# A contraction's input waits cut into quarters, sums taken in by halves, and a gather in two banks

## The chip, the cores and the metric

The kernel runs on one core of a Trainium2 chip. The metric is the device time of one execution in microseconds; the time before is the median of three runs. A profile of one execution goes with it: every instruction of the engines (TensorE is PE, its weight load PEld, VectorE is DVE, ScalarE is ACT, GpSimd is POOL, the queue that issues most transfers SP), every transfer, and the clock that was granted to TensorE.

## The reference, cut to what matters

The input has 256 rows of 1024 in float32. Two blocks follow each other, each of two layers. In the first block a layer is a mixer (convolutions in layer 0, attention in layer 1), a residual with layer norm, and a mixture of 32 experts; in the second block a layer is attention, attention to a memory, and a wide MLP.

```python
def conv_mixers(x, w_in, conv_a, conv_b_w, conv_b_bias, norm_b_g, norm_b_b, w_out):
    u = jnp.einsum("bsd,de->bse", x, w_in)
    ...
    return jnp.einsum("bse,ed->bsd", jnp.concatenate([y_a, y_b], axis=-1), w_out)

x = layer_norm(DEEPNORM_ALPHA * x + mix, ln_mix_g[layer], ln_mix_b[layer])
ffn = hierarchical_moe(x, ...)      # two of 32 experts for each row: silu(gate) * up, then down

def squared_relu_mlp(n, w1, w2):    # w1: 1024 x 4096, w2: 4096 x 1024
    return jnp.square(jax.nn.relu(n @ w1)) @ w2
```

## The kernel before

All activations stay on the chip; the work of the kernel is to bring 573 MB of weights in and multiply. The five engines run separate programs that meet at semaphores. `me.wait(sem)` waits for the next count of a semaphore that the engine hasn't yet asked for, and `me.wait(sem, k)` for k counts further; `me.link(ins)` makes an engine wait for its own instruction; `me.barrier()` is where TensorE, ScalarE and VectorE meet.

**Dense products.** A weight tile is 256 x 512, one transfer on the SP queue into `raw`. ScalarE rounds it to `w_hi` (line 1101), VectorE subtracts to get the remainder `w_lo` (line 1426), and the two stand in a ring of six buffers. TensorE makes three products for each piece, so that the sum is nearly that of float32. The helper `mm` (line 634) issues all of its matmuls, so nearly all of them have that line. TensorE counts each used tile in `w_used`, and that frees its buffers. `cols_pair` makes a 512-wide piece of a product, channels on partitions, in two of the PSUM banks 0 to 3. `wide` makes a whole product of 256 x 1024 in the banks 4 to 7: for each of two halves of the columns (`nb`), over all tiles of the contraction, 12 matmuls of 512 columns a tile.

**The MLP** of the second block (two layers) runs in two parts, `f` = 0 and 1, each over half of the 4096 channels. Four `cols_pair` make four quarters of the hidden rows. For each, ScalarE takes the ReLU out of PSUM, squares it and rounds it to `fh` (line 1106), and VectorE subtracts to get `fl` (line 2070) and counts `fh_done`. Then `wide` contracts fh and fl with 16 tiles of w2, eight for each half of the columns; it begins with a wait for all four counts:

```python
for nb in range(FF // 2 // TW):
    cols_pair(TW)
me.wait(fh_done, FF // 2 // TW)
wide(fh, fl, FF // 2 // P, first=f == 0, final=f == 1)
```

**The first output projection** (layer 0 of the first block) is written out by itself. The sums of the two column halves lie in banks 0, 1 and 2, 3. The order of the tiles is: columns 0 then 1 over the first half of the contraction, columns 0 then 1 over the second, two tiles each. VectorE then waits until every tile is used, and for each half of the columns adds x times a factor to the sums (line 1577) and takes statistics (line 1458). A barrier follows. Behind it POOL issues the router's small loads `rw` and `rbias` (lines 608 to 611), VectorE and ScalarE finish the layer norm, TensorE turns the rows, ScalarE forms xT, and TensorE makes the router's logits.

**The expert loops** (one in each layer of the first block) go over 32 experts, four in a round. Ahead of each, SP fills a ring of 24 tiles; inside, SP loads two tiles whenever two have been used. The rows of four experts are gathered by matmuls with `pick`: `gather(range(0, 4))` and `gather(range(4, 8))` make 16 matmuls each into the same bank, GATHERED, and VectorE copies it to `xe` after each (`take_xe`, line 1693). Ahead of the loop these two halves have nothing beside them; inside the loop they lie beside other work. Bank 3, TURN, is used inside the loop by `turn_hs`.

Of the kernel before, what the change touches and what calls it, by code (L numbers as in the profile page):

```python
# [28 lines left out]
P = 128  # L29
D = 1024  # L30
KT = D // P
# [27 lines left out]
FF = 4096  # L59
# [6 lines left out]
TW = 512  # L66
# [89 lines left out]
def build(nc, a, out):  # L156
# [22 lines left out]
    with ctx:  # L179
# [6 lines left out]
        PS = ctx.enter_context(nc.psum_tensor("PS", [P, 8, 512], F32))  # L186
# [10 lines left out]
        x = sb("x", [P, NH2, D])  # L197
# [67 lines left out]
        rT, fh, fl = scoped([("rT", [P, 2, 1024], F32), ("fh", [P, FF // P // 2, T], F32R), ("fl", [P, FF // P // 2, T], F32R)])  # L265
# [6 lines left out]
        w_used = sem("w_used")  # L272
# [41 lines left out]
        xe_ready = sem("xe_ready")  # L314
# [25 lines left out]
        sq_in, fh_done = sem("sq_in"), sem("fh_done")  # L340
# [287 lines left out]
        def _(pe):  # L628
            me = Engine(pe, pe_link, pe_stage, STAGES)
# [3 lines left out]
            def mm(outp, lhsT, rhs, start, stop):  # L633
                return pe.matmul(outp, lhsT, rhs, start=start, stop=stop, skip_group_check=True)  # L634

            def tile(width_only=None):

                d = me.d
                if me.fresh:
                    me.wait(turn_ready)  # L640
                    me.fresh -= 1
                pe.wait_ge(lo_ready, d + 1)
                me.n += 1
                me.d += 1
                return tile_view(w_hi, d % CNV, d), tile_view(w_lo, d % CNV, d)
# [41 lines left out]
                            last = mm(o, wl[:, k, ch], ah[:, kt, :], False, stop)  # L687
                    last.then_inc(w_used, 1)

            def wide(actsh, actsl, kts, first=True, final=True):  # L690

                for nb in range(2):
                    for kg in range(0, kts, TK):
                        wh, wl = tile()
                        for half in range(NH2):
                            tok = slice(half * P, half * P + P)
                            for k in range(TK):
                                kt = kg + k
                                last = three(PS[:, 4 + 2 * nb + half, :], actsh[:, kt, tok], actsl[:, kt, tok], wh[:, k, :], wl[:, k, :],
                                             first and kt == 0, final and kt == kts - 1)  # L700
                        last.then_inc(w_used, 1)
# [27 lines left out]
            for i, (blk, j) in enumerate(PE_TAPS):  # L729
                first = i == 0 or PE_TAPS[i - 1][0] != blk  # L730
                stop = i + 1 == len(PE_TAPS) or PE_TAPS[i + 1][0] != blk
                last = mm(PS[:, 4 + blk, 0:T], diag[:, i, :], pb[:, blk, j:j + T], first, stop)
# [4 lines left out]
            for blk in range(4):  # L737
                last = mm(PS[:, 4, 0:T], ones[:, :], gb[:, blk, :], blk == 0, blk == 3)
            last.then_inc(chan_mean, 1)
            me.wait(sq_ready)  # L740
            for blk in range(4):
                last = mm(PS[:, 5, 0:T], ones[:, :], tc[:, blk, :], blk == 0, blk == 3)
            last.then_inc(chan_mean, 1)
            me.wait(ya_split)
            for part, kgs in enumerate(OUT_GROUPS):
                if part == 1:
                    me.wait(mix_split)
                for nb in range(2):
                    bank = 2 * nb
                    for kg in kgs:  # L750
                        wh, wl = tile()
                        for half in range(NH2):
                            tok = slice(half * P, half * P + P)
                            for k in range(TK):
                                kt = kg * TK + k
                                last = three(PS[:, bank + half, :], ah[:, kt, tok], al[:, kt, tok], wh[:, k, :], wl[:, k, :], kt == 0, kt == KT - 1)
# [3 lines left out]
            def router_and_experts(layer):  # L760
# [3 lines left out]
                for kt in range(KT):  # L764
                    if kt % 2 == 0:
                        me.wait(xT_ready)
                    for half in range(NH2):
                        last = mm(PS[:, 0, half * 64:half * 64 + NR], xT[:, kt, half * P:half * P + P], rw[:, kt, :],
                                  kt == 0 and half == 0, kt == KT - 1)
# [13 lines left out]

                GU, GATHERED, DOWN, TURN = 0, 1, 2, 3

                def gather(kts):

                    for k in kts:
                        for half in range(NH2):
                            last = mm(PS[:, GATHERED, (k % 4) * P:(k % 4 + 1) * P], x[:, half, k::KT],  # L790
                                      pick[:, half, :, :].rearrange("p j c -> p (j c)"), half == 0, half == 1)
                    last.then_inc(picked, 1)

# [41 lines left out]
                me.wait(pick_ready)  # L835
                me.wait(back_ready)
                gather(range(0, 4))
                me.wait(xe_ready)
                gather(range(4, 8))
                n0 = me.n  # L840
                with pe.Fori(0, NE // QUAD) as e:
                    me.enter(e, {xe_ready.name: 2, pick_ready.name: 1, share_built.name: QUAD, ye_ready.name: QUAD, back_ready.name: QUAD,
# [107 lines left out]
            for layer in range(DEPTH):  # L950
# [12 lines left out]
                for rows in (qrow, krow):  # L963
                    me.wait(rows_ready)
                    for b in range(3):
                        for h in (2 * b, 2 * b + 1):
                            for half in range(NH2):
                                last = pe.transpose(PS[0:MLA_QK, 4 + b, (h % 2) * T + half * P:(h % 2) * T + half * P + P],  # L968
                                                    rows[:, half, h * MLA_QK:(h + 1) * MLA_QK], ident[:, :])
# [42 lines left out]
                for b in range(4):  # L1012
                    for kt in (2 * b, 2 * b + 1):
                        for half in range(NH2):
                            c = (kt % 2) * T + half * P
                            last = pe.transpose(PS[:, 4 + b, c:c + P], memx[:, half, kt * P:(kt + 1) * P], ident[:, :])
                    last.then_inc(mem_turned, 1)
                for step in range(N_MAPS + 3):
# [9 lines left out]
                    if 2 <= step <= N_MAPS + 1:  # L1028
                        me.wait(prob_ready)
                        i = step - 2  # L1030
                        for c in range(3):
                            last = pe.transpose(PS[:, 2 + i % 2, c * P:(c + 1) * P], sc[:, i % 3, c * P:(c + 1) * P], ident[:, :])  # L1032
# [19 lines left out]
                for step in range(CROSS_H + 1):  # L1052
                    if step < CROSS_H:
# [3 lines left out]
                        for half in range(NH2):  # L1057
                            for q in range(2):
                                last = mm(PS[:, h % 2, half * T:(half + 1) * T], cqT[:, 2 * h + q, half * P:half * P + P], ckT[:, 2 * h + q, :], q == 0, q == 1)
                        last.then_inc(x_scored, 1)  # L1060
                    if step >= 1:
                        h = step - 1
                        me.wait(x_prob)
                        for m in range(2):
                            for half in range(NH2):
                                last = pe.transpose(PS[:, 2 + h % 2, m * T + half * P:m * T + half * P + P],
                                                    csc[:, h % 2, half * T + m * P:half * T + m * P + P], ident[:, :])
                        last.then_inc(x_turned, 1)
                        me.wait(x_copied)
                        for q in range(2):  # L1070
                            for m in range(2):
                                c = h * CROSS_HD + q * P
                                last = mm(PS[:, 4 + h, q * T:(q + 1) * T], cv[:, m, c:c + P], cpT[:, h % 2, m * T:(m + 1) * T], m == 0, m == 1)
# [7 lines left out]
                for f in range(2):  # L1081
                    for nb in range(FF // 2 // TW):
                        cols_pair(TW)
                    me.wait(fh_done, FF // 2 // TW)
                    wide(fh, fl, FF // 2 // P, first=f == 0, final=f == 1)

# [332 lines left out]
        def _(dve):  # L1421
# [7 lines left out]
            me = Engine(dve, dve_link, dve_stage, STAGES, split_tile)  # L1429
# [90 lines left out]
            tt_copy = dve.tensor_copy  # L1520
# [17 lines left out]
            for j in range(CONV_B):  # L1538
                for c in mine:
                    w = colB[:, 4 * j + c:4 * j + c + 1]  # L1540
                    if j == 0:
                        last = ts(gb[:, c, :], pb[:, c, 0:T], w, colA[:, ROW_BIAS + c:ROW_BIAS + c + 1], ALU.mult, ALU.add)
                    else:
                        last = stt(out=gb[:, c, :], in0=pb[:, c, j:j + T], scalar=w, in1=gb[:, c, :], op0=ALU.mult, op1=ALU.add)  # L1544
# [11 lines left out]
            for blk in range(4):  # L1556
                last = stt(out=gb[:, blk, :], in0=PS[:, 4, 0:T], scalar=-1.0 / 512, in1=gb[:, blk, :], op0=ALU.mult, op1=ALU.add)
# [9 lines left out]
            for blk in range(4):  # L1567
                last = tt(gb[:, blk, :], gb[:, blk, :], tc[:, 2, :], ALU.mult)
# [2 lines left out]
            tt(al[:, 4:8, :], gb[:, :, :], ah[:, 4:8, :], ALU.subtract).then_inc(mix_split, 1)  # L1571
            for nb in range(2):
                me.wide_half(KG, False)
            me.e.wait_ge(w_used, me.n)
            for nb in range(2):
                for half in range(NH2):
                    last = stt(out=x[:, half, nb * TW:(nb + 1) * TW], in0=x[:, half, nb * TW:(nb + 1) * TW], scalar=ALPHA,
                               in1=PS[:, 2 * nb + half, :], op0=ALU.mult, op1=ALU.add)
                me.link(last)
                last = piece_stats(nb)  # L1580
# [3 lines left out]
            def router_and_experts(layer):  # L1584
# [83 lines left out]
                GATHERED, DOWN, TURN = 1, 2, 3  # L1668
# [18 lines left out]
                    me.wait(share_turned)  # L1687
                    tt_copy(back[:, j, :], PS[:, DOWN, 0:T]).then_inc(back_ready, 1)  # L1688

                def take_xe(part):  # L1690

                    me.wait(picked)
                    tt_copy(xe[:, 4 * part:4 * part + 4, :, :].rearrange("p k j c -> p (k j c)"), PS[:, GATHERED, :]).then_inc(xe_ready, 1)

                def gated():

# [2 lines left out]

                build_pick(lambda j: slice(j, j + 1))  # L1700
                take_xe(0)
                take_xe(1)
                n0 = me.n
                with dve.Fori(0, NE // QUAD) as e:
                    me.enter(e, {picked.name: 2, share_turned.name: QUAD, silu_done.name: QUAD})
# [14 lines left out]
                for nb in range(2):  # L1720
                    for half in range(NH2):
                        last = stt(out=x[:, half, nb * TW:(nb + 1) * TW], in0=x[:, half, nb * TW:(nb + 1) * TW], scalar=ALPHA,
                                   in1=PS[:, 4 + 2 * nb + half, :], op0=ALU.mult, op1=ALU.add)
# [3 lines left out]
                with dve.If(more > 0):  # L1727
                    dve.drain().then_inc(o["mm"], 1)
                    dve.drain().then_inc(o["add"], 1)
                    with dve.Fori(0, NE) as e:  # L1730
                        for half in range(NH2):
# [6 lines left out]
                            for nb in range(2):  # L1738
                                last = tt(x[:, half, nb * TW:(nb + 1) * TW], x[:, half, nb * TW:(nb + 1) * TW], PS[:, nb, :], ALU.add)
# [6 lines left out]
            for c in range(2):  # L1746
                last = piece_stats(c)
# [74 lines left out]
            for c in range(2):  # L1822
                last = piece_stats(c)
# [3 lines left out]
            for half in range(NH2):  # L1827
                last = stt(out=x[:, half, :], in0=x[:, half, :], scalar=stat[:, 88 + 2 * half:89 + 2 * half], in1=lnp[:, 0, :],
                           op0=ALU.subtract, op1=ALU.mult)
# [13 lines left out]
            for half in range(NH2):  # L1843
                last = ts(ang[:, half, :], inv_freq[:, :], posq[:, half:half + 1], None, ALU.mult)
# [16 lines left out]
            for l in range(DEPTH):  # L1861
                for j in range(2):
                    c = 32 + 2 * l + j
# [14 lines left out]
            for layer in range(DEPTH):  # L1878
# [25 lines left out]
                for half in range(NH2):  # L1904
                    ts(cq[:, half, 0:QR], cq[:, half, 0:QR], stat[:, 104 + half:105 + half], None, ALU.mult)
                    last = ts(cq[:, half, QR:QR + KVR], cq[:, half, QR:QR + KVR], stat[:, 106 + half:107 + half], None, ALU.mult)
                last.then_inc(rows_ready, 1)
                split_banks(3, gain=row + ROW_Q, signal=True)
                for j in range(4):
# [4 lines left out]
                    elif j == 3:  # L1914
                        for half in range(NH2):
                            kv = PS[:, b + half, 0:384].rearrange("p (h c) -> p h c", c=P)
                            tt_copy(krow[:, half, 288:576].rearrange("p (h c) -> p h c", c=MLA_QK)[:, :, 0:MLA_NOPE], kv[:, :, 0:MLA_NOPE])
                            last = tt_copy(v2[:, half, 192:384].rearrange("p (h c) -> p h c", c=64), kv[:, :, MLA_NOPE:P])
# [24 lines left out]
                for half in range(NH2):  # L1943
# [3 lines left out]
                    for h in range(MLA_H):  # L1947
                        last = tt_copy(k3[:, h, MLA_NOPE:MLA_QK], kr)
# [4 lines left out]
                for b in range(4):  # L1953
                    me.wait(mem_hi)
                    for kt in (2 * b, 2 * b + 1):
                        last = stt(out=al[:, kt, :], in0=PS[:, 4 + b, (kt % 2) * T:(kt % 2 + 1) * T],
                                   scalar=colA[:, row + ROW_MEM + kt:row + ROW_MEM + kt + 1], in1=ah[:, kt, :], op0=ALU.mult, op1=ALU.subtract)
# [158 lines left out]
```

## Time and profile before

| | us |
|---|---|
| median of 3 runs (2434.18 to 2437.45) | 2437.04 |
| the profiled execution | 2440.23 |
| its span, first to last instruction | 2438.5 |
| TensorE busy | 2028.8 (83%) |
| VectorE busy | 895.3 (37%) |
| ScalarE busy | 730.4 (30%) |

Busy times of engines overlap, and none of them says what ends last. That is read from the chain of waits: it begins at the last instruction and goes back, at each step to what released it. Times within the span are counted from its start.

### The profile page before, as it was taken

The page shows a single profiled execution, that of the slowest core. Times are in us where ns is not written, and L with a number is a line of the kernel's source. Part 1 is how long each engine was busy: PE and PEld are TensorE (multiplying, and loading weights), DVE is VectorE, ACT ScalarE, POOL GpSimd, SP SyncE. Part 2 cuts the span into 40 slices and gives each one's busy share as a digit, 9 for nine tenths or more (in the row PEclk, how much of TensorE's full clock was granted, in tenths as well). Part 3 has the DMA queues.
Part 4 walks back from the last instruction along what each step waited for, and adds up shares of the span by engine and source line. Part 5 has one row for each costly group of instructions (what it writes and reads, how often), then busy time and mean ns, then how long its engine had stood idle before and what let it go on. Part 6 is the DMA issues. An engine that isn't in the chain of part 4 may idle for free.

```text
span 2438.5 us, 30693 instructions
## 1 busy us (share of the span) xinstructions
PE 2028.8 (83%) x11899; PEld 1486.3 (61%) x11899; DVE 895.3 (37%) x1859; ACT 730.4 (30%) x1194; POOL 81.2 (3%) x100
## 2 busy tenths in 40 slices
PE   5878988888787779888888387997899979978997
PEld 5754544444385554444444287785888868768896
DVE  3942111111164441111111455653534546635443
ACT  4321101001134311001010244543534445435452
POOL 1900000000000000000000000000000000000000
PEclk9978999999988879999999697988999979899998
DMA  7156999999951259999999362332454533324551
GB/s 256 44 210 247 422 422 422 422 422 422 413 197 38 91 196 423 422 422 422 422 422 422 136 185 74 100 129 89 146 173 158 135 124 96 104 78 141 165 185 45
DMA packets 147037, 575.34 MB, mean 236 GB/s; under 512 B 12626, under 2 KB 24860, under 8 KB 97788
## 3 DMA queue, kind: packets, MB, share of 16 engines
q1 hardware_dynamic: 144732, 566.75, 60.9%
q0 software_dynamic: 2208, 7.28, 1.0%
q8 instruction: 63, 1.03, 0.2%
q14 instruction: 34, 0.28, 0.0%
HBM read 572.93 MB, written 1.05 MB: 235 GB/s over the span
## 4 chain that ended last, share of the span: by engine, by line
PE 61%; DMA 18%; DVE 8%; ACT 5%; SPq 5%; issue 2%; DVEq 0%; ACTq 0%; POOL 0%; PEldq 0%; PEld 0%; POOLq 0%
PE PS L634 57%; DMA raw_more<-in_expert_w_up_dram 11%; DMA raw<-in_expert_w_up_dram 7%; SPq L502 4%; PE PS L711 2%; DVE gb L1544 1%; DVE w_lo L1426 1%; ACT L1106 1%; ACT sp L1106 1%; ACT PS L1106 1%; PE PS L1032 1%; PE PS L968 0%; ACT w_hi L1101 0%; DMA rbias<-in_router_expert_b_dram 0%; SPq L447 0%
## 5 line engine op out<-in xcount | busy, mean ns | idle before, releaser
L1426 DVE TENSOR_TENSOR w_lo<-raw,w_hi 128x1024 fp32r<-128x1024 f32 (+3 forms) x324 | 379.6, 1179 | 391.2 <-ACT w_hi L1101 388.9
L1101 ACT ACTIVATE w_hi<-raw 128x1024 fp32r<-128x1024 f32 (+3 forms) x324 | 326.1, 1015 | 366.1 <-PE PS L634 342.9
L634 PE MATMUL PS<-ah,w_hi 128*128 128x256 f32 x1216 | 351.2, 289 | 8.5 <-DVEq L403 6.4
L634 PE MATMUL PS<-al,w_hi 128*128 128x256 f32 x1216 | 348.7, 287 | 0.0
L634 PE MATMUL PS<-ah,w_lo 128*128 128x256 f32 x1216 | 348.3, 286 | 0.0
L634 PEld LDWEIGHTS PS<-ah,w_hi 128*128 128x128 f32 x1216 | 238.2, 196 | 9.5 <-issue 9.0
L634 PEld LDWEIGHTS PS<-al,w_hi 128*128 128x128 f32 x1216 | 237.9, 196 | 0.1
L634 PEld LDWEIGHTS PS<-ah,w_lo 128*128 128x128 f32 x1216 | 237.7, 195 | 0.0
L634 PE MATMUL PS<-raw_more,xe 128*32 128x512 f32 x1024 | 136.5, 640 | 53.1 <-DMA raw_more<-in_expert_w_up_dram 53.1
L634 PE MATMUL PS<-raw,xe 128*32 128x512 f32 x1024 | 137.4, 650 | 48.3 <-DMA raw<-in_expert_w_up_dram 46.5
L634 PE MATMUL PS<-w_hi,ah 128*128 128x512 f32 (+4 forms) x408 | 159.3, 391 | 14.1 <-DVEq L403 9.8
L1688 DVE COPY back<-PS 128x256 f32<-128x256 f32 x64 | 27.0, 422 | 357.0 <-PE PS L826 357.0
L634 PE MATMUL PS<-w_hi,al 128*128 128x512 f32 (+4 forms) x408 | 155.7, 382 | 0.0
L634 PE MATMUL PS<-w_lo,ah 128*128 128x512 f32 (+4 forms) x408 | 155.3, 381 | 0.0
L634 PE MATMUL PS<-ye,back 64*128 64x512 f32 x544 | 149.7, 672 | 1.7 <-ACT ye L1106 1.7
L634 PE MATMUL PS<-pick,x 128*128 128x128 f32 x576 | 144.6, 407 | 7.7 <-DVE pick L1676 6.1
L634 PEld LDWEIGHTS PS<-fold,hs 128*128 128x128 f32 x512 | 124.7, 328 | 36.4 <-issue 36.4
L634 PEld LDWEIGHTS PS<-pick,x 128*128 128x128 f32 x576 | 140.2, 334 | 8.4 <-issue 6.3
L1106 ACT ACTIVATE hs<-PS 128x512 f32<-128x512 f32 x64 | 38.2, 597 | 344.6 <-PE PS L634 344.6
L634 PE MATMUL PS<-fold,hs 128*128 128x64 f32 x512 | 131.6, 400 | 0.0
L634 PE MATMUL PS<-w_hi,fh 128*128 128x512 f32 x256 | 106.3, 415 | 18.8 <-DVE fl L2070 18.8
L634 PEld LDWEIGHTS PS<-raw,xe 128*32 128x32 f32 x1024 | 32.8, 117 | 146.0 <-DMA raw<-in_expert_w_up_dram 95.2
(323 smaller groups left out, 2483.2 us busy)
## 6 DMA issues: line engine op xcount, KB each, us to landing
raw<-in_expert_w_up_dram SPq DMA_DIRECT2D x128, 1024.0 KB, 25.9
raw_more<-in_expert_w_up_dram SPq DMA_DIRECT2D x128, 1024.0 KB, 26.2
raw<-in_expert_w_down_dram SPq DMA_DIRECT2D x64, 1024.0 KB, 23.3
raw_more<-in_expert_w_down_dram SPq DMA_DIRECT2D x64, 1024.0 KB, 22.9
raw<-in_mlp_w_dram SPq DMA_DIRECT2D x128, 512.0 KB, 3.8
raw<-in_cross_wkv_dram SPq DMA_DIRECT2D x32, 512.0 KB, 4.2
raw<-in_odd_w_qkv_dram SPq DMA_DIRECT2D x24, 512.0 KB, 7.9
raw<-in_even_w_in_dram SPq DMA_DIRECT2D x20, 512.0 KB, 9.4
```

The source lines that it names most:

```text
L502: sp.dma_start(dst.rearrange("p s c -> p (s c)"), src).then_inc(raw_loaded[n], 16)
L634: return pe.matmul(outp, lhsT, rhs, start=start, stop=stop, skip_group_check=True)
L711: last = pe.transpose(PS[:, b0 + b, c:c + P], src[:, half, kt * P:(kt + 1) * P], ident[:, :])
L1032: last = pe.transpose(PS[:, 2 + i % 2, c * P:(c + 1) * P], sc[:, i % 3, c * P:(c + 1) * P], ident[:, :])
L1101: act.activation(tile_view(w_hi, d % CNV, d), tile_view(raw, slots[n], d), ACT.Copy).then_inc(hi_ready, 1)
L1106: return act.activation(out_, in_, func, **kw)
L1426: dve.tensor_tensor(tile_view(w_lo, d % CNV, d), tile_view(raw, slots[n], d), tile_view(w_hi, d % CNV, d), ALU.subtract).then_inc(lo_ready, 1)
L1544: last = stt(out=gb[:, c, :], in0=pb[:, c, j:j + T], scalar=w, in1=gb[:, c, :], op0=ALU.mult, op1=ALU.add)
L1688: tt_copy(back[:, j, :], PS[:, DOWN, 0:T]).then_inc(back_ready, 1)
```

## The change

In the MLP the one wait for four counts of fh_done becomes a wait for one count ahead of every second tile of the first half of the columns; each stands ahead of the tiles that read that quarter of fh and fl. In the first output projection VectorE waits for all tiles but the last two before it takes the first half of the columns, and for all of them before the second half. Ahead of each expert loop the second gather goes into bank TURN, and TensorE issues it without a wait for the copy of the first.

```diff
-            def wide(actsh, actsl, kts, first=True, final=True):
+            def wide(actsh, actsl, kts, first=True, final=True, quarters=False):
 
                 for nb in range(2):
                     for kg in range(0, kts, TK):
+                        if quarters and nb == 0 and kg % (TW // P) == 0:
+                            me.wait(fh_done)
                         wh, wl = tile()
...
-                def gather(kts):
+                def gather(kts, bank=1):
...
-                            last = mm(PS[:, GATHERED, (k % 4) * P:(k % 4 + 1) * P], x[:, half, k::KT],
+                            last = mm(PS[:, bank, (k % 4) * P:(k % 4 + 1) * P], x[:, half, k::KT],
...
                 gather(range(0, 4))
+                gather(range(4, 8), TURN)
                 me.wait(xe_ready)
-                gather(range(4, 8))
                 n0 = me.n
...
-                    me.wait(fh_done, FF // 2 // TW)
-                    wide(fh, fl, FF // 2 // P, first=f == 0, final=f == 1)
+                    wide(fh, fl, FF // 2 // P, first=f == 0, final=f == 1, quarters=True)
...
-            me.e.wait_ge(w_used, me.n)
             for nb in range(2):
+                me.e.wait_ge(w_used, me.n - 2 * (1 - nb))
                 for half in range(NH2):
...
-                def take_xe(part):
+                def take_xe(part, bank=1):
...
-                    tt_copy(xe[:, 4 * part:4 * part + 4, :, :].rearrange("p k j c -> p (k j c)"), PS[:, GATHERED, :]).then_inc(xe_ready, 1)
+                    tt_copy(xe[:, 4 * part:4 * part + 4, :, :].rearrange("p k j c -> p (k j c)"), PS[:, bank, :]).then_inc(xe_ready, 1)
...
                 take_xe(0)
-                take_xe(1)
+                take_xe(1, TURN)
```

## Rows read from the trace of the kernel before

**Rows 1.** The page: the span, and transfer rates in 40 equal slices of it.

```profile
span 2438.5 us, 30693 instructions
...
GB/s 256 44 210 247 422 422 422 422 422 422 413 197 38 91 196 423 422 422 422 422 422 422 136 185 74 100 129 89 146 173 158 135 124 96 104 78 141 165 185 45
```

**Rows 2.** Stretches ahead of the first expert loop: busy times, granted clock, transfer share, GB/s.

```profile
174.00:176.00 2.00, 2.00 (x11) 2.00 (x10) 0.00 (x0) 0.00 (x0) 0.00 (x0) 0.50 0.95 389
182.00:184.00 2.00, 0.33 (x2) 0.00 (x0) 1.67 (x10) 0.21 (x1) 0.00 (x0) 0.50 0.00 0
```

**Rows 3.** The chain across the first gap of the MLP: start, us, what.

```profile
1761.41 1.03 ACT rT L1106
...
1762.83 1.06 ACT rT L1106
...
1763.92 1.07 ACT fh L1106
1764.98 0.02 issue
1765.01 1.24 DVE fl L2070
1766.24 0.04 issue
```

**Rows 4.** The page: the group of the contraction's first matmuls, idle before at its end.

```profile
L634 PE MATMUL PS<-w_hi,fh 128*128 128x512 f32 x256 | 106.3, 415 | 18.8 <-DVE fl L2070 18.8
```

**Rows 5.** Stretches of the MLP: PE, PEld, DVE, ACT, POOL busy, granted clock, transfers.

```profile
1765.00:1770.00 5.00, 3.71 (x9) 2.94 (x10) 2.36 (x2) 0.92 (x1) 0.00 (x0) 0.50 0.33 87
1775.00:1859.00 84.00, 84.00 (x546) 76.42 (x545) 39.62 (x33) 40.01 (x39) 0.00 (x0) 1.00 0.58 182
```

**Rows 6.** TensorE in order of time after the first gap: start, us.

```profile
1766.29 0.80 PE L634 MATMUL PS<-w_hi,fh 128*128 128x512 f32 x1 [4.91 <-DVE fl L2070]
...
1771.12 0.40 PE L634 MATMUL PS<-w_lo,fh 128*128 128x512 f32 x1
1771.35 0.39 PE L634 MATMUL PS<-w_hi,fh 128*128 128x512 f32 x1
...
1775.80 0.40 PE L634 MATMUL PS<-w_hi,fl 128*128 128x512 f32 x1
```

**Rows 7.** VectorE in order of time across the first gap.

```profile
1759.69 1.23 DVE L1426 TENSOR_TENSOR w_lo<-raw,w_hi 128x1024 fp32r<-128x1024 f32 x1 [1.65 <-ACT w_hi L1101]
...
1766.15 1.22 DVE L1426 TENSOR_TENSOR w_lo<-raw,w_hi 128x1024 fp32r<-128x1024 f32 x1
```

**Rows 8.** TensorE in order of time, from a contraction to the next sums.

```profile
1813.29 0.39 PE L634 MATMUL PS<-w_lo,fh 128*128 128x512 f32 x1
1813.52 0.28 PE L634 MATMUL PS<-ah,w_hi 128*128 128x256 f32 x1
...
1815.91 0.28 PE L634 MATMUL PS<-ah,w_lo 128*128 128x256 f32 x1
```

**Rows 9.** The chain of the whole span: TensorE's pieces behind the four gaps.

```profile
1766.29 93.48 PE PS L634 x576
1864.38 47.81 PE PS L634 x192
...
2281.35 93.63 PE PS L634 x576
2379.59 47.89 PE PS L634 x192
```

**Rows 10.** VectorE in order of time behind the first output projection.

```profile
153.65 1.28 DVE L1577 SCALAR_TENSOR_TENSOR x<-x,PS 128x512 f32<-128x512 f32 x2 [11.78 <-PE PS L634]
...
156.18 1.27 DVE L1577 SCALAR_TENSOR_TENSOR x<-x,PS 128x512 f32<-128x512 f32 x2
```

**Rows 11.** The chain from the router's loads to the first expert loop.

```profile
161.52 10.00 DMA rbias<-in_router_expert_b_dram
...
190.32 4.09 PE PS L634 x16
...
194.44 0.70 DVE xe L1693
...
195.18 4.19 PE PS L634 x16
```

**Rows 12.** ScalarE in order of time behind the first output projection.

```profile
163.65 3.75 ACT L1106 ACTIVATE xT<-PS,colC 128x256 f32<-128x256 f32 x8 [2.50 <-PE PS L711]
```

## The prediction

> **What bounds the kernel now.** I read the page first, for the span and for where transfers saturate, then the chain that ended last, and then only the three places that the diff touches, each by the chain there, the order in time on one engine, and the granted clock.
>
> The page gives a span of 2438.5 us on the one core, and a strip of transfer rates in which two long stretches stand at 422 GB/s [rows 1]. These are the two expert loops. They run on transfers, so a change inside them would be worth little; but this diff changes only what lies ahead of them. Just before the first loop the transfer engines do nothing: the ring of expert weights is full and waits for TensorE [rows 2]. A loop that begins earlier with the same full ring refills earlier by as much, so what is saved ahead of it should arrive at the end whole.
>
> The MLP at the end of each of the two layers is bound by TensorE itself. There the chain is TensorE but for one gap at the start of each contraction: TensorE has finished the last pair of sums, and waits while ScalarE takes the ReLU out of PSUM, squares it, rounds it to fh, and VectorE forms the remainder fl [rows 3]. The page's group of first matmuls w_hi,fh puts the idle time ahead of it at 18.8 us, all of it ended by fl [rows 4]. There are two contractions in each of two layers, so four gaps of some 4.7 us.
>
> A second loss comes with each gap. The granted clock is 1.00 (2.4 GHz) while TensorE works without a break, as over the 84 us from 1775 to 1859, and 0.50 (1.2 GHz) in the five microseconds around its return from the gap [rows 5]. In the order of time on TensorE this shows directly: the first eleven starts of the contraction take from 1766.29 to 1771.12, and later ones, from 1771.35 to 1775.80, come 19 in 4.45 us, 0.2342 us apart [rows 6].
>
> **First edit: the MLP contraction waits quarter by quarter.** It removes one wait for all four fh_done and adds four waits, ahead of tiles 0, 2, 4 and 6 of the first half. At its start the first three quarters have long been formed, since they belong to earlier pairs of sums; only the fourth is late. It is asked for after six tiles. A tile is 12 matmuls, 12 x 0.2342 = 2.81 us, so after 16.9 us; fl comes 4.9 us after the last pair. It is hidden by six tiles of TensorE's own work, with 12 us to spare. So the whole 18.8 us goes.
>
> What is late next, then? Behind the waiting TensorE stand the weight tiles, split in six buffers by ScalarE and VectorE. Five are split when TensorE stops: the last w_lo begins at 1759.69 and takes 1.23 us [rows 7]. The sixth can only be split after the same ReLU, square and fl, from 1766.15, ready at 1767.4. Without the gap TensorE wants it at 1761.4 + 5 x 2.81 = 1775.5. That is 8 us of slack; after it VectorE spends 1.22 us on a tile and TensorE 2.81. So nothing takes the place of the gap. The wait instructions themselves, 16 in all, stand in TensorE's queue behind matmuls; where the kernel has such a handover now, from the contraction to the next pair of sums, the next matmul starts 0.23 us after the last, in step [rows 8]. I cost them at nothing; at 0.04 us each, the steps called issue in that chain [rows 3], they would be 0.6 us.
>
> The clock: with no gap there is no fall. In the two contractions that end a layer the chain has 47.81 and 47.89 us for 192 matmuls; at the full pitch they are 192 x 0.2342 + 0.16 for the last to end = 45.13. The excess is 2.68 + 2.76. In the other two the chain runs on into the next 384 matmuls of sums, 93.48 and 93.63 us for 576 [rows 9]; the sums at full clock are 2.39 us for 20, 0.1195 apart [rows 8], so 384 x 0.1195 + 44.97 + 0.16 = 91.0, and the excess is 2.5 + 2.6. Together 10.5 us. The direct count at the first gap, 4.83 us less 11 x 0.2342, gives 2.25, four times that 9.0. I take 10, between the two, and keep 0 and 10.5 as ends.
>
> The Trainium skill, page "TensorE: Matmul & The Clock Gate", section "HAM oscillation — how this bites in real kernels", says that an idle gap sends the array back to half rate, and prices it at the throttled time times one half. The trace agrees: 4.83 us at half clock would be 2.4 us a gap, an estimate by that page of 9.7 us for four, and the sum would be 0.3 us smaller.
>
> First edit: 18.8 + 10 = 28.8 us; ends 18.2 (no clock back, the waits paid) and 29.3.
>
> **Second edit: VectorE takes the first sums of the first output projection by halves.** Today VectorE waits for the last matmul, 11.78 us idle, and then does two additions and two statistics for each half; the first half's begin at 153.65 and the second half's at 156.18 [rows 10]. The new wait lets the first half go two tiles earlier, when its sums are whole: 24 matmuls, 5.6 us, before TensorE ends, and its 2.5 us fit into that. Other banks of PSUM are written meanwhile. Nothing else is queued on VectorE then. After TensorE's end only the second half remains: 2.53 us less, once (the other layer's sums are taken in by halves already).
>
> Does it arrive? The barrier behind it releases POOL, which issues the router's small loads; the last of them, issued at 161.52, lands 10.00 us later and is what the router's matmuls wait for [rows 11]. These loads share the engines with the expert ring. If their landing were tied to the ring's own end, the edit would give nothing: that is the lower end, 0. But after they land at 171.5 the ring still moves 389 GB/s [rows 2], so they didn't wait for it to end. I take the full 2.5. If the landing came at once, the router would wait for xT instead, which ends at 163.65 + 3.75 = 167.4, and that moves too: 171.5 - 167.4 + 2.5 = 6.6 is the upper end [rows 12].
>
> The Trainium skill, page "DMA: Bandwidth & Descriptors", section "Queues, rings and completion order", says that an engine goes round its queues packet by packet. By that rule a load issued 2.5 us earlier lands about 2.5 us earlier, and the sum stays at this value rather than 0.
>
> **Third edit: the first gather of each expert loop in two banks.** Now 16 matmuls, a copy of 0.70 us on VectorE, and only then the next 16, from 190.32 to 195.18 [rows 11]. With a second bank the second 16 follow on the first, and the copy runs beside their 4.19 us. The gap is 195.18 - 190.32 - 4.09 = 0.77 us, in two layers 1.5. No work is added; the bank taken, that of the later turn, is written again only after the loop's wait for the second copy. Ends 0 and 1.5: the matmuls are as long at either clock here, 4.09 and 4.19.
>
> **The sum.** 28.8 + 2.5 + 1.5 = 32.8 us. The profiled execution took 2440.2 us, 1.7 outside its span, so 2407.4 by its own time. The median of the runs shown is 2437.0, 3.2 lower, which gives 2404.2. I say 2405. Its own range, from the ends above and 3 us for the spread of the runs, is 2398 to 2411.
>
> **The rivals.** First, the gaps go but the clock stays as it is, because something else breaks the stretch (a tile late by a few microseconds): 18.8 + 4.0 = 22.8 off 2437, 2414. For it: in the router's stage the clock stands at 0.50 though TensorE works there between its waits [rows 2]. Against it: no break is in sight in the 84 us that run now. 1 in 10.
>
> Second, the weight tiles become the bound. The sixth tile would have to come 8 us later than traced. Then a pause stands inside the contraction in place of the one ahead of it; with half of 18.8 us and the clock given back, 9.4 + 4.0 remain: 2424. 1 in 20.
>
> Third, the router's loads land where they do now: 2.5 us less, 2407. 3 in 20, and inside the main range.
>
> On the other side: the clock falls in a longer unbroken stretch. Today's longest in the MLP is 93.6 us [rows 9]; it would become some 46 + 91 + 45 = 182 us, twice, and no row shows such a one. At half clock each microsecond of work costs another, so the 32.8 us are gone once more than 33 us worth of full-clock work, 16 us in each layer, runs at 1.2 GHz. If all beyond 93 us did, 2 x 89, the time would be 2437 - 33 + 178 = 2582. Against it: 1.00 to the last slice of the 84 us. 3 in 100.
>
> **Chances.** 2405 and the third rival together 0.8, the first 0.1, the second 0.05, the clock 0.03, the rest 0.02. Faster 0.95, the same (within 0.2%, 4.9 us, about what a measurement of this kernel can tell) 0.02, slower 0.03. The range for 8 in 10: 2398 to 2414.
>
> **What would show it.** Right: no idle time ended by fl ahead of the group w_hi,fh; one TensorE piece of some 182 us in each MLP at 1.00; VectorE's first additions of the output projection some 5 us before TensorE's last matmul; the barrier 2.5 us sooner, and the router's last load landing about 169; the two first gathers without a gap. Wrong: waits on w_lo inside the contraction, 0.50 inside the long stretch, or expert loops longer than before.

## The result, and the profile after

The changed kernel takes 2393.35 us (median of 4 runs, 2389.88 to 2395.47) against 2437.24 us of before (4 runs, 2434.18 to 2438.89): a ratio of 0.982, 95% interval 0.9803 to 0.9837, so 40 to 48 us faster. The forecast had the direction and named the places, but 32.8 us as the sum, and the range of 2398 to 2414 ends 4.6 us short of the time. Two later comparisons on other occasions gave 0.9836 (0.9817 to 0.9856) and 0.983 (0.9817 to 0.9844): 39.5 and 41.9 us.

The MLP first. The chain of the changed kernel has one piece of TensorE in each layer (start, us, what) where [rows 9] had two pieces behind gaps:

```profile
1701.17 183.15 PE PS L634 x1152
...
2199.63 183.09 PE PS L634 x1152
```

1152 matmuls are all the sums and contractions of a layer's MLP. The same work took 197.9 us before, from the start of the first sums at 1714.30 to the end of the piece that starts at 1864.38 in [rows 9]. TensorE in order of time at the place of the first gap shows the contraction's first matmul in step behind the last sum, as in [rows 8] and unlike [rows 6]. The fence below it is one stretch of 174 us within the piece, columns as in [rows 5]: the granted clock is 1.00.

```profile
1748.01 0.28 PE L634 MATMUL PS<-ah,w_lo 128*128 128x256 f32 x1
1748.13 0.39 PE L634 MATMUL PS<-w_hi,fh 128*128 128x512 f32 x1
1748.36 0.40 PE L634 MATMUL PS<-w_hi,fl 128*128 128x512 f32 x1
```

```profile
1706.00:1880.00 174.00, 174.00 (x1104) 157.19 (x1103) 83.93 (x72) 88.95 (x90) 0.00 (x0) 1.00 0.57 178
```

VectorE in order of time there: it forms the late quarter of fl from 1751.93, and the sixth weight tile's remainder behind it, and TensorE does not wait for either.

```profile
1746.60 1.23 DVE L1427 TENSOR_TENSOR w_lo<-raw,w_hi 128x1024 fp32r<-128x1024 f32 x1 [1.65 <-ACT w_hi L1102]
1751.93 1.23 DVE L2071 TENSOR_TENSOR fl<-rT,fh 128x1024 fp32r<-128x1024 f32 x1 [4.10 <-ACT fh L1107]
1753.07 3.49 DVE L1427 TENSOR_TENSOR w_lo<-raw,w_hi 128x1024 fp32r<-128x1024 f32 x3
```

The first output projection, VectorE in order of time and then the chain's step for the router's last load: VectorE takes the first half of the columns 5.4 us ahead of the second, where [rows 10] had both behind TensorE's end, and the router's last load is issued at 159.41, 5.40 us after TensorE's end at 154.01; in [rows 11] it was 7.90 us after TensorE's end, which was at 153.62.

```profile
148.60 1.28 DVE L1578 SCALAR_TENSOR_TENSOR x<-x,PS 128x512 f32<-128x512 f32 x2 [6.49 <-PE PS L634]
...
154.04 1.28 DVE L1578 SCALAR_TENSOR_TENSOR x<-x,PS 128x512 f32<-128x512 f32 x2 [2.83 <-PE PS L634]
```

```profile
159.41 9.02 DMA rbias<-in_router_expert_b_dram
```

The surprise stands behind the gathers. TensorE in order of time, the kernel before and then the changed one, with the gathering matmuls (pick,x; the first 16 of the kernel before are in [rows 11]) and the first 32 matmuls of the expert loop (raw,xe):

```profile
195.18 4.17 PE L634 MATMUL PS<-pick,x 128*128 128x128 f32 x16 [0.78 <-DVE xe L1693]
200.22 5.67 PE L634 MATMUL PS<-raw,xe 128*32 128x512 f32 x32 [0.86 <-DVE xe L1693]
```

```profile
187.21 7.91 PE L634 MATMUL PS<-pick,x 128*128 128x128 f32 x32 [3.06 <-DVE pick L1677]
195.97 3.64 PE L634 MATMUL PS<-raw,xe 128*32 128x512 f32 x32 [0.86 <-DVE xe L1694]
```

The gap of 0.78 us is gone, as forecast. But the loop's first 32 matmuls also take 3.64 us in place of 5.67, in the second layer 3.64 in place of 5.95. The granted clock goes with it: it was 0.50 when the loop began, and is 1.00. The first fence has the starts of both loops in the kernel before, the second one a stretch of the changed kernel, columns as in [rows 5].

```profile
200.00:204.00 4.00, 3.78 (x20) 1.02 (x24) 1.76 (x11) 0.00 (x0) 0.00 (x0) 0.50 0.20 37
892.00:896.00 4.00, 3.45 (x20) 0.84 (x24) 2.09 (x11) 0.00 (x0) 0.00 (x0) 0.50 0.12 20
```

```profile
194.00:200.00 6.00, 5.14 (x40) 2.35 (x40) 2.37 (x11) 0.30 (x1) 0.00 (x0) 1.00 0.28 83
```

### The profile page after: what moved, and what is told of

The parts are those of the page before. It is cut to its first block, busy times and chain, and to the rows that moved or that the text cites. A ratio compares the mean times of both kernels' runs of the same rounds, so it can differ in the third digit from the quotient of the medians.

```text
span 2393.8 us, 30705 instructions
## 1 busy us (share of the span) xinstructions
PE 2011.4 (84%) x11899; PEld 1474.2 (62%) x11899; DVE 894.0 (37%) x1859; ACT 729.6 (30%) x1194; POOL 81.2 (3%) x100
## 4 chain that ended last, share of the span: by engine, by line
PE 60%; DMA 20%; DVE 8%; SPq 5%; ACT 4%; issue 2%; DVEq 0%; ACTq 0%; POOL 0%; PEldq 0%; PEld 0%; POOLq 0%
PE PS L634 56%; DMA raw_more<-in_expert_w_up_dram 11%; DMA raw<-in_expert_w_up_dram 8%; SPq L502 4%; PE PS L713 2%; DVE gb L1545 2%; DVE w_lo L1427 1%; ACT L1107 1%; ACT sp L1107 1%; ACT PS L1107 1%; PE PS L1034 1%; PE PS L970 0%; ACT w_hi L1102 0%; SPq L447 0%; DMA rbias<-in_router_expert_b_dram 0%
## 5 line engine op out<-in xcount | busy, mean ns | idle before, releaser
L634 PEld LDWEIGHTS PS<-raw_more,xe 128*32 128x32 f32 x1024 | 30.3, 113 | 149.7 <-DMA raw_more<-in_expert_w_up_dram 112.0
```

## The experiments

Three theories stood. P: the sum of the prediction holds, and the rest is luck of the runs. Q: the first gathers, now without a pause, bring the clock up for the loop's first expert, and that is worth some 5 us more. R: the rest was gained in the second block outside the MLP, which the two profiles show 5 us shorter too.

**The three edits one by one**, and the changed kernel beside them, on one chip.

The MLP's hunks alone:

```diff
+                        if quarters and nb == 0 and kg % (TW // P) == 0:
+                            me.wait(fh_done)
...
-                    me.wait(fh_done, FF // 2 // TW)
```

> Only the MLP edit. Theory P (the prediction's sum): 28.8 us faster than before, 18.8 of idle and 10 of clock. Theory Q (the extra gain comes from the clock behind the first gathers): also about 29, since the gathers are as before. Theory R (the extra gain lies in the second block outside the MLP, and comes with the MLP edit): about 34. The two expert loops should be as long as before in all three.

2406.27 us against 2434.19: 27.9 us, interval of the ratio 0.9861 to 0.9904 (23 to 34 us). Its two MLPs are pieces of 182.10 and 183.15 us. The interval takes in P and Q; R's 34 is at its edge, and the loops' starts are as slow as before (5.79 and 5.71 us).

The output projection alone:

```diff
-            me.e.wait_ge(w_used, me.n)
             for nb in range(2):
+                me.e.wait_ge(w_used, me.n - 2 * (1 - nb))
```

> Only the first output projection by halves. Theory P: 2.5 us faster. Theory Q: 2.5 to 3.5, since the router's last load took 9.0 us to land in the changed kernel against 10.0. Theory R has nothing here: 2.5. The load's issue should be 2.5 us earlier from TensorE's last matmul.

2431.01 us: 3.2 us, interval 0.9976 to 1.0001 (5.8 faster to 0.2 slower), which is too wide to tell the theories apart by itself. The load was issued 5.40 us after TensorE's end, 2.5 us earlier than in [rows 11], and took 9.93 us where it had taken 10.00, so its landing moved with its issue.

The gathers alone:

```diff
                 gather(range(0, 4))
+                gather(range(4, 8), TURN)
                 me.wait(xe_ready)
-                gather(range(4, 8))
...
-                take_xe(1)
+                take_xe(1, TURN)
```

> Only the first gather in two banks. Theory P: 1.5 us faster, two gaps of 0.77 us, and the first 32 matmuls of each expert loop take 5.7 and 6.0 us as before. Theory Q: 6 to 7 us faster, since the clock stands at 1.00 when the loop starts and the first 32 matmuls take 3.6 us. Theory R: 1.5.

2428.31 us: 5.9 us, interval 0.9964 to 0.9989 (2.7 to 8.8). P and R had 1.5, which is outside; Q had 6 to 7, which is inside. TensorE in order of time at the first loop:

```profile
191.49 7.85 PE L634 MATMUL PS<-pick,x 128*128 128x128 f32 x32 [3.06 <-DVE pick L1676]
200.20 3.64 PE L634 MATMUL PS<-raw,xe 128*32 128x512 f32 x32 [0.86 <-DVE xe L1693]
```

> The changed kernel once more, beside its three parts. If the parts add up, this is their sum: P 32.8 us, Q about 39 us, and what goes beyond is spread of the runs. R: 43 us or more, and more than the sum of the three parts by 4 us or so.

2394.67 us: 39.5 us (35 to 45): Q's 39 is inside, P's 32.8 is not, and R's 43 is not excluded by this run alone. The parts sum to 27.9 + 3.2 + 5.9 = 37.0. There is no gain from their being together that these runs can tell.

**The pause filled.** That the loop starts faster with the third edit does not yet say that the clock does it: a bank, an order and two copies changed with it. So the kernel before again, order and bank kept, with four matmuls in the pause whose sums nobody reads:

```diff
                 gather(range(0, 4))
+                for _ in range(4):
+                    mm(PS[:, TURN, 0:P], ident[:, :], x[:, 0, 0:P], True, True)
                 me.wait(xe_ready)
                 gather(range(4, 8))
```

> The kernel before, with four matmuls of 128 columns into an unused bank between the two first gathers: the second gather still waits for the copy, but TensorE works in the pause, which becomes about 0.3 us longer. Theory Q (the clock decides): the clock stays at 1.00 into the loop, its first 32 matmuls take 3.6 us in place of 5.7 and 6.0, and the kernel is 3 to 4 us faster than before though TensorE does more. Rival S (the second bank, the order or the copies make the gain, not the clock): 5.7 and 6.0 us stay, and the kernel is 0.6 us slower.

2430.62 us against 2436.0: interval 0.9971 to 0.9996, 1 to 7 us faster with more work. TensorE in order of time has the pause filled by the four matmuls (8 records, x,ident); the stretch below it, columns as in [rows 5], holds the loop's start:

```profile
189.98 4.07 PE L634 MATMUL PS<-pick,x 128*128 128x128 f32 x16 [3.29 <-DVE pick L1678]
193.89 1.06 PE L634 MATMUL PS<-x,ident 128*128 128x128 f32 x8
194.83 4.07 PE L634 MATMUL PS<-pick,x 128*128 128x128 f32 x16
199.77 3.64 PE L634 MATMUL PS<-raw,xe 128*32 128x512 f32 x32 [0.86 <-DVE xe L1695]
```

```profile
199.00:204.00 5.00, 4.23 (x36) 1.64 (x37) 2.50 (x12) 0.51 (x1) 0.00 (x0) 1.00 0.37 118
```

The second gather starts 4.85 us after the first, as late as before, and the loop's start takes 3.64 us at a clock of 1.00, in both layers. Bank, order and copies are those of before, so the rival S is out: the clock is the cause of the faster start, and TensorE's work in the pause is all that was changed to get it.

**The MLP's pauses filled**, to take the two terms of the first edit apart: the waits of before, with 18 matmuls of 512 columns in each pause, into a bank that ScalarE has read.

```diff
+            def keep_busy(bank, n):
+
+                for _ in range(n):
+                    mm(PS[:, bank, :], ah[:, 0, 0:P], al[:, 0:2, :].rearrange("p k t -> p (k t)"), True, True)
...
-                    me.wait(fh_done, FF // 2 // TW)
+                    me.wait(fh_done, FF // 2 // TW - 1)
+                    keep_busy(2 * (me.g % 2), 18)
+                    me.wait(fh_done)
```

> The kernel before, with 18 matmuls of 512 columns (4.2 us at full clock) into a free bank in each of the four pauses ahead of the MLP contraction, which keep their length. It takes the two terms of the MLP edit apart. If the half clock behind the pause is due to TensorE's idleness: 10 us faster than before, the contraction's first eleven starts take 2.6 us in place of 4.8, and the idle time ended by fl falls to some 2 us of 18.8 while the chain is as long. If the slow start has another cause (the first reads of fh and fl, say): no change.

2424.01 us against 2436.0: interval 0.9936 to 0.9963, 9 to 16 us faster. TensorE's pieces behind the pauses, in the chain (as [rows 9]), and the first pause in order of time:

```profile
1758.98 91.32 PE PS L634 x576
1854.93 45.26 PE PS L634 x192
...
2265.42 91.31 PE PS L634 x576
2361.37 45.26 PE PS L634 x192
```

```profile
1753.90 4.27 PE L634 MATMUL PS<-al,ah 128*128 128x512 f32 x18
1758.98 0.50 PE L634 MATMUL PS<-w_hi,fh 128*128 128x512 f32 x1 [0.81 <-DVE fl L2077]
```

The clock behind that pause is 1.00, where [rows 5] had 0.50:

```profile
1758.98:1763.98 5.00, 5.00 (x21) 4.06 (x22) 1.82 (x2) 1.06 (x1) 0.00 (x0) 1.00 0.34 105
```

The pieces are 2.2, 2.6, 2.3 and 2.6 us shorter than in [rows 9], 9.7 us together, while the first pause is as long as before (4.91 us from the last sum to the contraction, 4.89 before). Of the 18.8 us of idle time ended by fl in [rows 4] 2.4 are left in the four pauses, since the added matmuls fill them. That is the clock's share by itself; the idle time is the other.

**Another pause.** The same pattern stands ahead of the transposes of normed rows, where TensorE is idle behind a wide product: for 3.7 us at three of the five places that were tried, and for 4.8 us at the two ahead of the MLPs. The changed kernel, with 14 such matmuls at each (three hunks like this one; one of them runs in the second layer alone):

```diff
                 wide(ah, al, KT)
 
+                keep_busy(0, 14)
                 turn(xn, b0=4, pieces=2)
```

> The changed kernel, with 14 matmuls of 512 columns (3.3 us) into a free bank ahead of the five transposes of normed rows that follow a wide product in the second block, where TensorE is idle for 3.7 us. If the clock falls there only for idleness, it stays at 1.00 through the 16 transposes (2.4 us in place of 3.7) and the first sums: 5 to 14 us faster than the changed kernel, 45 to 54 us faster than before. Rival: the split of the transposed rows on ScalarE and VectorE is what the sums wait for, and no more than 1 to 2 us a place (5 us) or nothing comes of it.

2387.93 us, 0.9799 of before (0.9785 to 0.9814), 48 us faster. It was then run beside the changed kernel:

> The changed kernel beside the one that is kept busy, on one chip. With the stages that the change touches counted over all profiled executions (MLP 2 x 14.7, router 3.1, loop starts 2 x 3.3) the change is worth 39 us; if the 32.8 us of the sum were right and the rest luck, 33.

> The changed kernel with 14 matmuls of 512 columns ahead of the five transposes, once more, now beside the changed kernel. From the profiled executions: transposes 1.97 us in place of 3.67 and the sums behind them at full pitch at once, 5 to 9 us faster than the changed kernel. If the difference of the earlier medians was luck of the runs: 0 to 2.

2395.09 us (0.983, 0.9817 to 0.9844) and 2388.50 us (0.9802, 0.9789 to 0.9815): 6.6 us apart, and the intervals do not meet. For the changed kernel 38 to 45 us takes in the 39 and not the 33 that its expectation set against each other. The transposes ahead of the MLP, in the chain of the changed kernel and then of the kept busy one; the last fence has the granted clock of these transposes, in the same order and with columns as in [rows 5]:

```profile
1697.49 3.67 PE PS L713 x16
1701.17 183.15 PE PS L634 x1152
```

```profile
1692.83 1.97 PE PS L718 x16
...
1695.37 182.34 PE PS L634 x1152
```

```profile
1697.40:1701.20 3.80, 3.71 (x18) 3.71 (x19) 2.51 (x7) 2.52 (x6) 0.00 (x0) 0.50 0.00 0
1692.80:1694.80 2.00, 1.97 (x16) 1.73 (x16) 1.17 (x4) 1.28 (x4) 0.00 (x0) 1.00 0.00 0
```

The transposes take 1.97 us at full clock. The sums then begin 0.57 us later, 0.1 us behind VectorE's second piece of the split of the turned rows (it ends at 1695.27); the profile names no releaser, but the times fit a wait for that split, which the slower transposes had hidden. So a part of the 1.7 us is given back there, and the rival that the expectation of the first run named is right in part: 6.6 us over five places are 1.3 us a place. This is the fastest version run.

## Why the prediction was wrong

**The third edit's term is the step that failed.** The prediction had it as two gaps of 0.77 us, 1.5 us, with ends of 0 and 1.5, "the matmuls are as long at either clock here, 4.09 and 4.19". That holds of the gathers. It was not asked of what stands behind them. The first 32 matmuls of each loop begin at a clock of 0.50 in the kernel before, and they do depend on it. From the first gather to the start of the matmul that follows these 32 the profiled executions have, in the first and the second layer:

| | first layer, us | second layer, us |
|---|---|---|
| before | 15.50 | 15.89 |
| MLP alone | 15.74 | 15.56 |
| projection alone | 15.17 | 15.82 |
| MLP pauses filled | 15.20 | 13.59 |
| gather pause filled | 13.36 | 13.50 |
| gathers alone | 12.28 | 12.32 |
| changed kernel, three profiles | 12.33, 12.30, 12.31 | 12.31, 12.31, 12.36 |

The means with and without the edit, the row of the filled gather pause left out, are 12.3 against 15.4 and 15.2: 6.0 us where 1.5 stood. The prediction used the clock in the MLP, and did not carry it to the one other place where a pause of TensorE was taken away.

**The first edit was right, a little small.** 28.8 us stood; without the edit an MLP has 197.7 us on average over eight, with it 183.0 over eight: 2 x 14.7 = 29.3. The clock's term is borne out by itself: 9.7 us with the pauses filled, against 10. The other 19.6 stand beside 18.8 us of idle time. The prediction's estimate from the Trainium skill, page "TensorE: Matmul & The Clock Gate", section "HAM oscillation — how this bites in real kernels", was 9.7 us for the clock; these pieces agree with it.

**The second edit was right.** 2.5 us stood. The load's issue moved by 2.5 us against TensorE's end. From that end to the first gather five profiles without the edit have 36.3 to 37.0 us, mean 36.7, and four of the changed kernel and this edit alone have 33.2 to 34.1, mean 33.6: 3.1 us. The load landed 14.4 to 15.3 us after TensorE's end with the edit and 17.7 to 18.3 us without, so the third rival is out. Besides its earlier issue it took a little less time, 9.4 us on average (9.0 to 9.9) against 10.2 (9.8 to 10.4); whether that belongs to the edit is open. A landing that follows its issue agrees with the round-robin rule of the Trainium skill, page "DMA: Bandwidth & Descriptors", section "Queues, rings and completion order".

**The loops passed the gain on whole.** From the matmul behind those first 32 to the end of the loop there are 457.6 us before and 457.7 after in the first layer, 458.2 in both in the second. The other seven executions of the table have 456.3 to 459.0.

**What remains.** 29.3 + 3.1 + 6.0 = 38.4 us come from stages that the diff touches, 5.6 more than the sum of the prediction, and 4.5 of these are the third edit's. The comparisons gave 43.9, 39.5 and 41.9. So the mis-sized terms are half of the 11.1 us by which the first comparison passed the sum; 38.4 us would have put the forecast at 2398.6, just inside the range. The 5 us by which the two profiles differ in untouched stages of the second block can't be put down to the change: the stretch from the second loop's end to the first MLP, 357.6 us before and 354.3 after, is 357.2 in another profile of the changed kernel, and 352.8, 354.4 and 357.7 in three kernels whose code in that stretch is the code of before (projection alone, gathers alone, gather pause filled). Theory R falls with that. The execution profiled before, at 2440.23 us, was also a long one: 23 runs of before in one comparison reached from 2430.0 to 2442.2. The 3 us that the prediction left for the spread were too few, and the first comparison had only four runs a side. Whether a microsecond or two more belongs to the change stays open; the third comparison's interval, 38 to 45 us, takes the 38.4 in.

**The range** was also not what its ends give. They add up to 18.2 and 37.4 us, which with 3 us for the spread is 2397 to 2422 and not 2398 to 2411. The measured time lies below both; with 6.0 for the third edit's upper end in place of 1.5 the lower bound would have been 2392.

**The other rivals.** No weight tile was waited for in the contraction, and 174 us without a break ran at 1.00: the first two rivals are out, and a long stretch does not bring the clock down here.

## What to carry to other kernels

When a pause of TensorE is removed, price what comes after it, not only the pause: look up the granted clock of the next dense stretch, and ask whether its matmuls depend on it, even if those around the pause don't. Where the pause itself can't be removed, a few matmuls into a bank nobody reads can keep the clock up, as in the three kernels with filled pauses here, which were 5.4, 12.0 and 6.6 us faster than the same kernel without the added work. And before a difference in an untouched stage is put down to a change, see how that stage varies over several executions of kernels that share it.

## What the runs showed that was not expected

Gathering matmuls take nearly as long at either clock: 4.18 us for 16 where it was 0.50 throughout, 4.07 where it was 1.00. Yet a pause among them goes with the clock of the stretch behind them. A pause of 0.78 us left the loop's first 32 matmuls at 5.2 to 6.0 us in seven of eight starts, and without a pause they took 3.64 in all eight of the gathers alone and the changed kernel. In the kernel before, the clock was already up in the second gather of the first layer and fell within it; in the kernel with the MLP's pauses filled it stayed at 0.50 through that gather, and in the one with the gather pause filled it stayed at 1.00. These are the second gathers of the three, in this order, columns as in [rows 5]:

```profile
195.20:197.00 1.80, 1.80 (x8) 1.80 (x8) 0.00 (x0) 0.00 (x0) 0.00 (x0) 1.00 0.00 0
197.00:199.40 2.40, 2.36 (x10) 2.06 (x9) 0.00 (x1) 0.00 (x0) 0.00 (x0) 0.61 0.00 0
```

```profile
195.60:199.80 4.20, 4.17 (x16) 3.88 (x16) 0.00 (x0) 0.00 (x0) 0.00 (x0) 0.50 0.00 0
```

```profile
194.80:199.00 4.20, 4.10 (x18) 3.88 (x16) 0.06 (x1) 0.00 (x0) 0.00 (x0) 1.00 0.00 0
```

The eighth start, in the second layer of the kernel with the MLP's pauses filled, took 3.64 us in spite of the pause: the clock at a given instruction is not the same in every execution. Untouched stages differ too. Of the 4.9 us between 352.8 and 357.7 above, 4.4 lie between the same two groups of transposes ahead of the MLP, 86.9 us apart in the projection alone and 91.4 in the gather pause filled; the first of these groups ran at 1.00 in the one (1.97 us) and at 0.50 in the other (3.68 us). That the clock makes the whole difference is not shown.
